# HGRN2 heads 1 to 7: two weight units are split on ScalarE and VectorE instead of GpSimd

## The chip, the cores and the metric

The kernel runs on one core of a Trainium2 chip. The metric is the device time of one execution in microseconds (us), as the median of several runs. TensorE is written PE, VectorE DVE, ScalarE ACT, GpSimd POOL and the queue that issues the transfers SP, as the profile writes them.

## The reference, cut to what matters

Two layers, each a token mixer and a gated MLP with a causal convolution, run over 1024 prompt tokens and 8 streams of 16 tokens (1152 rows in all, D = 1024). The mixer of layer 0 is HGRN2 with 8 heads:

```
proj = x @ w_in                       # columns: q | fz | i (the values v) | g (the gate)
q = silu(q)
f = lb + (1 - lb) * sigmoid(fz);  logf = log(f);  k = 1 - f
b = cumsum(logf)                      # the scan
o_t = S_t^T q_t,  S_t = diag(f_t) S_{t-1} + k_t v_t^T
out = (rms_norm(o) * norm_g * silu(g)) @ w_out
```

The mixer of layer 1 is a gated linear attention with 4 heads, and the rest is as in layer 0. Everything is in 32 bit.

## The kernel before

**Split products.** A product of 32-bit values is made of three matmuls on rounded operands (`mm3`, L770 to L772): hi times hi, hi times lo and lo times hi, where hi is the value rounded to the type `fp32r` and lo is the remainder, value minus hi. So each weight unit (a tile of 128x1024) that a transfer brings into a slot `ring_raw[s]` is first split: hi is written to `ring_hi[s]` (a copy or a multiplication by one), and then lo = raw - hi to `ring_lo[s]`, which lies at the address of `ring_raw[s]`.

**A head.** A head of HGRN2 uses four units: slot 0 holds the weights of fz (for k and f), slot 1 those of q, slots 2 and 3 together those of v and gate. Heads run in a loop: pass i (1 to 7) of each engine's loop does the projections and the scan of head i and finishes the output of head i - 1. Pass 0 and the last, pass 8, stand outside the loop. Who splits what in passes 1 to 7 before the change: slots 0 and 1 are rounded by ACT and their remainders taken by DVE, one pass ahead, in the level stretch (`round_early`, `rest_early`, L1647); slots 2 and 3 are split by POOL (`vg_units`, calling `split`, L700 and L703), as soon as the transfers for them land. SP issues those transfers when PE has done the last v/gate product of the pass before.

**The order of one pass**, as each engine's program is written:

- PE: the projection for k from slot 0 (three chunks of 384 tokens); transposes of keys (L891); state products (L912, L933); the projection for q from slot 1; the output products of the head before (L965, L967); then `MERGED`: level 0 of the scores (L1021), the v/gate products of token tiles 0 and 1, level 1, tile 2, level 2, and so on, to the last level (L1005) and tile 8. Tile 0 is the first to use slots 2 and 3.
- DVE: gate factors (L1804, L1806), `stream_values` (L1696), the chain of states (L1717), new stream states (L1737); then, for the head of this pass, f (L1546), k = 1 - f (L1549), the scan (L1563), the differences of level 0 (`sub`, L1579), q times its sigmoid in three chunks (L1637), level 0's products with k and q (`decay`, L1595, L1596), copies of the outputs (`take_o`, L1793), and the levels 1 to 6.
- ACT: the sigmoid for f in three chunks from the banks of the k projection, which waits for PE's L933; Ln; Exp of level 0; the sigmoid of q in three chunks; the squares of the outputs (`h_junk`), which wait for `take_o`; Exp of level 1, and so on. All ACT operations have L1197. Ln, Exp, Sigmoid and Sqrt are each preceded by a load of a table (ACT_TABLE_LOAD) where the function before was of another kind.

PE's level x waits for DVE's `decay(x)`, which waits for ACT's Exp of that level, which waits for DVE's `sub(x)`. `sub(0)` waits for the scan, and the scan for the Ln.

Of the kernel before, what the change touches and what calls it, by code (L numbers as in the profile page):

```python
# [62 lines left out]
HEADS_H, HEADS_G = 8, 4  # L63
# [16 lines left out]

U_H = 0
U_WH = U_H + 4 + 2 * (HEADS_H - 1)
U_F0 = U_WH + 8 - 2
U_R = U_F0 + 6 * GROUPS
U_G = U_R + 1
# [29 lines left out]
def build(nc, A, out):  # L117
# [4 lines left out]
    with ExitStack() as ctx:  # L122
# [137 lines left out]
        unit_split = sem("unit_split")  # L260
        early_hi = sem("early_hi")
        early_lo = sem("early_lo")
        tj_done = sem("tj_done")
        tj_hi = sem("tj_hi")
        tj_lo = sem("tj_lo")
# [421 lines left out]
        @block.gpsimd  # L687
        def _(pool):
            pool.wait_ge(start_dve, 1)
            pool.memset(att["h"]["a"][:, :, :], 0.0)  # L690
            pool.memset(att["h"]["qz"][:, :, :], 0.0).then_inc(start_pool, 1)

            def split(unit, slot, count, width=UNIT, by_act=0, skipped=0):
                if by_act:
                    pool.wait_ge(w_hi, by_act)
                    nc.gpsimd.tensor_tensor(ring_lo[slot][:, 0:width], ring_raw[slot][:, 0:width],
                                            ring_hi[slot][:, 0:width].bitcast(F32), ALU.subtract).then_inc(unit_split, 1)
                    return
                pool.wait_ge(slot_in[slot], count)
                nc.gpsimd.tensor_tensor(ring_hi[slot][:, 0:width], ring_raw[slot][:, 0:width],  # L700
                                        ones[:, :].to_broadcast([P, width]), ALU.mult).then_inc(unit_hi, 1)
                pool.wait_ge(unit_hi, unit + (1 - skipped))
                nc.gpsimd.tensor_tensor(ring_lo[slot][:, 0:width], ring_raw[slot][:, 0:width],  # L703
                                        ring_hi[slot][:, 0:width].bitcast(F32), ALU.subtract).then_inc(unit_split, 1)

            def add_shift(layer):

                pool.wait_ge(lnrow_in, 32 * (2 * layer + 2))
                for t in range(NT):
                    pool.wait_ge(ln_scaled, layer * NT + t + 1)  # L710
                    nc.gpsimd.tensor_tensor(tm[:, t, :], tm[:, t, :], ln_ffn[1][:, :], ALU.add).then_inc(ln_done, 1)

            def head_units(K, i, s0=0):
                for s in range(s0, K["units"]):
                    split(i * K["units"] + (K["unit0"] + s), s, slot_count(K["n"], i, s), skipped=(0 if K["n"] == "h" else 4))

            def vg_units(i):
                for s in (2, 3):
                    split(i * 2 + (U_H + s), s, slot_count("h", i, s))

            def out_units(layer, base, unit0):
                S, heads = (SIG["h"], HEADS_H) if layer == 0 else (SIG["g"], HEADS_G)

                pool.wait_ge(S["lvl_pe"].sem, S["lvl_pe"].at(heads - 1, NL - 1))
                for u, slot in enumerate(W_SLOTS[layer]):
                    split(unit0 + u, slot, 16 * (base[slot] + 1), by_act=(4 * layer + u - 3 if u >= 4 else 0), skipped=4 * layer)

            def ffn_units(base, unit0, skipped, first):
                def up(j, unit):
                    for s in range(4):  # L730
                        split(unit + s, s, (j + 1) * 16 + 16 * base[s], skipped=skipped)

                def down(j, unit):
                    for u, slot in enumerate(DOWN_SLOTS):
                        split(unit + u, slot, (j + 1) * 16 + 16 * base[slot], skipped=skipped)

                for x, slot, count in first:
                    split(unit0 + x, slot, 16 * (base[slot] + count), skipped=skipped)
                with pool.Fori(1, GROUPS) as j:
                    up(j, j * 6 + (unit0 - 2))  # L740
                    down(j - 1, j * 6 + (unit0 + 2))
                for u, slot in enumerate(DOWN_SLOTS_LAST):
                    split(unit0 + (6 * GROUPS - 2 + u), slot, 16 * (base[slot] + GROUPS + 1), skipped=skipped)

            head_units(KIND["h"], 0)
            with pool.Fori(1, HEADS_H) as i:
                vg_units(i)
            out_units(0, slot_base["wh"], U_WH)
            ffn_units(slot_base["f0"], U_F0, 4, ((2, 2, 1), (3, 3, 1)))
            split(U_R, R_SLOT, 16 * (slot_base["r"][R_SLOT] + 1), KD * RANK, skipped=4)  # L750
            split(U_G, 0, slot_count("g", 0, 0), skipped=4)
            add_shift(0)
            split(U_G + 1, 1, slot_count("g", 0, 1), skipped=4)

            pool.wait_ge(FSIG["down"].sem, DOWN_ALL)
            pool.wait_ge(ln_done, 2 * NT)
            pool.memset(att["g"]["a"][:, :, :], 0.0)
            pool.memset(att["g"]["qz"][:, :, :], 0.0).then_inc(start_pool, 1)
            head_units(KIND["g"], 0, 2)
            with pool.Fori(1, HEADS_G) as i:  # L760
                head_units(KIND["g"], i)
            out_units(1, slot_base["wg"], U_WG)
            ffn_units(slot_base["f1"], U_F1, 8, ((0, up_slot(1, 0, 0, 0), 0), (1, up_slot(1, 0, 0, 1), 0), (2, 2, 1), (3, 3, 1)))
            add_shift(1)
# [3 lines left out]
        def _(pe):  # L768
# [67 lines left out]
            def attention(K, i, first, last_):  # L836
# [1 line left out]
                S, tile = SIG[n], att[n]  # L838
                early = n == "h" and not first
                U = i * K["units"] + K["unit0"]  # L840
                vg_split = i * 2 + (U_H + 4) if early else U + K["units"]
                npj = S["kvp_pe"].per

                def wait(name, it, k):
# [134 lines left out]
                if not last_:  # L979
# [3 lines left out]
                    for what, x in order:  # L983
                        if what == "vg":
                            if x == 0:
                                pe.wait_ge(unit_split, vg_split)
                            if x < 2 and not first:
                                wait("o_add", i - 1, npj + x)
                            if x >= 2:
# [205 lines left out]
        def _(act):  # L1195
# [22 lines left out]
            def attention(K, i, first, last_):  # L1218
# [73 lines left out]
                if n == "h":  # L1292
                    if not first and not last_:
                        token_keys()
                    if not last_:
                        if not first:
                            wait("kvd_pe", i - 1, S["kvd_pe"].per)
                        def sigmoid_q(c):
                            wait("q_proj", i, c + 1)
                            activate(tile["q"][:, cols(c)], bank[SECOND_BANKS[c]][:, 0:CH], ACT.Sigmoid).then_inc(S["q_sig"].sem, 1)  # L1300

                        for c in range(NC):
                            wait("k_proj", i, c + 1)
                            activate(tile["c1"][:, cols(c)], bank[c][:, 0:CH], ACT.Sigmoid).then_inc(S["k_sig"].sem, 1)
                            if first and c < NC - 1:
                                sigmoid_q(c)
                        wait("forget", i, 1)
                        activate(tile["c0"][:, :], tile["c1"][:, :], ACT.Ln).then_inc(S["log_f"].sem, 1)
                        if first:
                            take_vg(0)  # L1310
                        level(0)
                        for c in range(NC - 1 if first else 0, NC):
                            sigmoid_q(c)
                        if first:
                            take_vg(1)
# [168 lines left out]
        def _(dve):  # L1484
# [37 lines left out]
            def attention(K, i, first, last_):  # L1522
# [20 lines left out]
                if not last_:  # L1543
                    if n == "h":
                        wait("k_sig", i, 3)
                        V.tensor_scalar(tile["c1"][:, :], tile["c1"][:, :], tile["span"][:, bass.ds(i, 1), 0],  # L1546
                                        tile["floor"][:, bass.ds(i, 1), 0], ALU.mult, ALU.add).then_inc(S["forget"].sem, 1)
                        wait("forget", i, 1)
                        V.tensor_scalar(tile["k"][:, :], tile["c1"][:, :], -1.0, 1.0, ALU.mult, ALU.add).then_inc(S["forget"].sem, 1)  # L1549
                        wait("log_f", i, 1)  # L1550
                        src = tile["c0"]
                    else:
                        for c in range(NC):
                            wait("z_abs", i, c + 1)
                            V.tensor_scalar(tile["c1"][:, cols(c)], bank[c][:, 0:CH], tile["bcol"][:, :], 0.0,
                                            ALU.add, ALU.min).then_inc(S["z_min"].sem, 1)
                        wait("z_min", i, 3)
                        wait("z_log", i, 1)
                        V.tensor_tensor(tile["c1"][:, :], tile["c1"][:, :], tile["c0"][:, :], ALU.subtract
                                        ).then_inc(S["scan_in"].sem, 1)  # L1560
                        wait("scan_in", i, 1)
                        src = tile["c1"]
# [520 lines left out]
```

## Time and profile before

| | |
|---|---|
| median of 3 runs | 2972.05 us (2970.08 to 2974.06) |
| the profiled execution, its own time | 2972.53 us |
| its span, first to last instruction | 2970.7 us |
| PE busy | 2915.5 us (98%) |
| DVE busy | 1654.6 us (56%) |
| ACT busy | 711.7 us (24%) |
| POOL busy | 913.0 us (31%) |

The HGRN2 heads take roughly the first fifth of the span; the loop's passes 1 to 7 follow one another at 72.7 us. Busy shares are means over stages; what a change costs or gives in one of them is read from the waits in that stage. Moments below are microseconds from the start of the span.

### The profile page before, as it was taken

What the parts mean: (1) busy time and instruction counts of PE and PEld (TensorE: products, weight loads), DVE (VectorE), ACT (ScalarE), POOL (GpSimd) and SP (SyncE); (2) the same over time, 40 slices, a digit from 0 to 9 for tenths busy, and PEclk for the clock granted to TensorE, in tenths of its full rate; (3) what the DMA queues carried; (4) which work ended last, traced back from release to release, by engine and by line L of the source; (5) the groups of instructions that cost most, each with busy time, mean ns of one, the idle gap of its engine ahead of it and who ended that gap; (6) DMA issues with size and microseconds to landing.
All of it is one profiled execution on the core that took longest, in us unless ns stands there. A gap on an engine that the chain in (4) does not pass through costs nothing.

```text
span 2970.7 us, 41990 instructions
## 1 busy us (share of the span) xinstructions
PE 2915.5 (98%) x16893; PEld 2706.4 (91%) x16893; DVE 1654.6 (56%) x2229; ACT 711.7 (24%) x1332; POOL 913.0 (31%) x396
## 2 busy tenths in 40 slices
PE   8999999999999999999998999999999999999998
PEld 8999999978999999999987888887899999999997
DVE  5777777776544444444465456557654444444446
ACT  4444444431111111111123334332111111111112
POOL 2111111131533333333236214213153333333324
PEclk9999999999999999999999999999999999999999
DMA  4111111131111111111022112204111111111102
GB/s 127 44 44 43 43 43 43 57 111 36 57 43 43 42 42 42 42 42 42 29 77 92 40 35 72 65 22 123 39 57 43 43 42 41 42 41 41 42 30 92
DMA packets 189918, 155.82 MB, mean 52 GB/s; under 512 B 7144, under 2 KB 173120, under 8 KB 189760
## 3 DMA queue, kind: packets, MB, share of 16 engines
q1 hardware_dynamic: 189836, 154.64, 16.8%
q8 instruction: 61, 1.00, 0.1%
q14 instruction: 21, 0.17, 0.0%
HBM read 135.34 MB, written 19.28 MB: 52 GB/s over the span
## 4 chain that ended last, share of the span: by engine, by line
PE 91%; DVE 4%; ACT 2%; issue 1%; POOL 1%; DMA 0%; POOLq 0%; SPq 0%; ACTq 0%; DVEq 0%
PE psum L770 27%; PE psum L772 27%; PE psum L771 27%; PE psum L1021 4%; PE psum L1005 1%; PE psum L804 1%; PE psum L912 1%; DVE stats L1505 1%; ACT h_junk L1197 0%; PE psum L965 0%; PE psum L891 0%; POOL ring_lo L703 0%; PE psum L967 0%; DVE tm L1955 0%; PE psum L933 0%
## 5 line engine op out<-in xcount | busy, mean ns | idle before, releaser
L700 POOL TENSOR_TENSOR ring_hi<-ring_raw,ones 128x1024 fp32r<-128x1024 f32 x181 | 388.8, 2148 | 1930.5 <-DMA ring_raw<-in_ffn_w_up 724.1
L770 PE MATMUL psum<-xt_hi,ring_hi 128*128 128x384 f32 (+1 forms) x2712 | 914.0, 337 | 13.3 <-DVE h_a L1629 4.3
L771 PE MATMUL psum<-xt_lo,ring_hi 128*128 128x384 f32 (+1 forms) x2712 | 911.5, 336 | 0.0
L772 PE MATMUL psum<-xt_hi,ring_lo 128*128 128x384 f32 (+1 forms) x2712 | 911.3, 336 | 0.0
L770 PEld LDWEIGHTS psum<-xt_hi,ring_hi 128*128 128x128 f32 (+1 forms) x2712 | 510.2, 188 | 25.8 <-issue 6.6
L771 PEld LDWEIGHTS psum<-xt_lo,ring_hi 128*128 128x128 f32 (+1 forms) x2712 | 510.3, 188 | 3.0 <-issue 0.4
L772 PEld LDWEIGHTS psum<-xt_hi,ring_lo 128*128 128x128 f32 (+1 forms) x2712 | 510.3, 188 | 2.2 <-issue 0.5
L703 POOL TENSOR_TENSOR ring_lo<-ring_raw,ring_hi 128x1024 fp32r<-128x1024 f32 x181 | 461.7, 2551 | 14.2
L770 PE MATMUL psum<-ring_hi,xt_hi 128*128 128x256 f32 (+1 forms) x1152 | 399.7, 347 | 4.9 <-POOL ring_lo L703 4.9
L772 PE MATMUL psum<-ring_hi,xt_lo 128*128 128x256 f32 (+1 forms) x1152 | 388.9, 338 | 0.0
L771 PE MATMUL psum<-ring_lo,xt_hi 128*128 128x256 f32 (+1 forms) x1152 | 388.4, 337 | 0.0
L1919 DVE TENSOR_TENSOR tm<-tm,psum 128x512 f32<-128x512 f32 x360 | 247.5, 688 | 242.4 <-PE psum L772 237.2
L770 PE MATMUL psum<-ring_hi,h_hi 128*128 128x512 f32 x792 | 309.1, 390 | 0.0
L772 PE MATMUL psum<-ring_hi,h_lo 128*128 128x512 f32 x792 | 308.8, 390 | 0.0
L771 PE MATMUL psum<-ring_lo,h_hi 128*128 128x512 f32 x792 | 308.7, 390 | 0.0
L1888 DVE TENSOR_SCALAR cv<-ax,params 128x1024 f32<-128x1024 f32 x88 | 52.8, 643 | 435.2 <-ACT ax L1197 435.2
L1197 ACT ACTIVATE ax<-psum 128x384 f32<-128x384 f32 (+2 forms) x176 | 67.5, 411 | 853.5 <-PE psum L772 853.5
L770 PEld LDWEIGHTS psum<-ring_hi,xt_hi 128*128 128x128 f32 x1152 | 219.4, 190 | 26.6 <-POOL ring_lo L703 5.3
L772 PEld LDWEIGHTS psum<-ring_hi,xt_lo 128*128 128x128 f32 x1152 | 219.0, 190 | 23.4
L771 PEld LDWEIGHTS psum<-ring_lo,xt_hi 128*128 128x128 f32 x1152 | 219.5, 191 | 21.0
L1890 DVE SCALAR_TENSOR_TENSOR cv<-ax,params,cv 128x1024 f32<-128x1024 f32 (+1 forms) x176 | 213.1, 1252 | 10.4 <-DVE cv L1888 3.2
L772 PEld LDWEIGHTS psum<-ring_hi,h_lo 128*128 128x128 f32 x792 | 148.7, 188 | 30.9
(198 smaller groups left out, 2978.2 us busy)
## 6 DMA issues: line engine op xcount, KB each, us to landing
ring_raw<-in_ffn_w_up SPq DMA_DIRECT2D x88, 512.0 KB, 3.8
ring_raw<-in_ffn_w_down SPq DMA_DIRECT2D x44, 512.0 KB, 3.9
tm<-in_x_prompt SPq DMA_DIRECT2D x16, 512.0 KB, 6.7
ring_raw<-in_hgrn_w_in SPq DMA_DIRECT2D x16, 512.0 KB, 5.3
ring_raw<-in_hgrn_w_in SPq DMA_DIRECT2D x32, 256.0 KB, 3.7
ring_raw<-in_gla_w_in SPq DMA_DIRECT2D x32, 256.0 KB, 4.1
x_scratch<-tm SPq DMA_DIRECT2D x9, 512.0 KB, 2.6
tm<-x_scratch SPq DMA_DIRECT2D x9, 512.0 KB, 6.9
```

Of the source, the lines that this page charges most:

```text
L700: nc.gpsimd.tensor_tensor(ring_hi[slot][:, 0:width], ring_raw[slot][:, 0:width], ones[:, :].to_broadcast([P, width]), ALU.mult).then_inc(u ...
L703: nc.gpsimd.tensor_tensor(ring_lo[slot][:, 0:width], ring_raw[slot][:, 0:width], ring_hi[slot][:, 0:width].bitcast(F32), ALU.subtract).the ...
L770: nc.tensor.matmul(dst, w_hi, x_hi, start=start, stop=False)
L771: nc.tensor.matmul(dst, w_hi, x_lo, start=False, stop=False)
L772: return nc.tensor.matmul(dst, w_lo, x_hi, start=False, stop=stop)
L804: last = nc.tensor.transpose(w_bank(layer, job)[:, k * P:(k + 1) * P], tm[:, t, kk * P:(kk + 1) * P], ident[:, :])
L912: last = nc.tensor.matmul(bank[b][:, x * dv:(x + 1) * dv], tile["kt"][:, c, :], tile["v"][:, c, :], start=True, stop=True)
L1021: last = nc.tensor.matmul(scores(x, t).rearrange("p (g w) -> p g w", w=m), ct[:, 0:level_keys(x)], queries, start=True, stop=True)
L1197: return nc.scalar.activation(*a, **k)
L1888: ins = V.tensor_scalar(dst, tap(0), param(f, 0), param(f, 3), ALU.mult, ALU.add)
L1890: ins = V.scalar_tensor_tensor(dst, tap(j), param(f, j), dst, ALU.mult, ALU.add)
L1919: V.tensor_tensor(x, x, bank[6 + n][:, :], ALU.add).then_inc(AD.sem, 1)
```

## The change

In passes 1 to 7, POOL's loop over `vg_units` is gone. ACT rounds the units of slots 2 and 3 between the sigmoid for f and the Ln, and DVE takes the remainders between k = 1 - f and the scan. PE's wait before tile 0 of the v/gate products is now for DVE's two remainders (`vg_lo`). Pass 0 is as before: POOL splits all four units of head 0. The constant `U_WH`, which counts POOL's splits for later waits, is adjusted to it. The transfers and the moments at which SP issues them are the same.

```diff
-U_WH = U_H + 4 + 2 * (HEADS_H - 1)
+U_WH = U_H + 4
...
-            def vg_units(i):
-                for s in (2, 3):
-                    split(i * 2 + (U_H + s), s, slot_count("h", i, s))
...
             head_units(KIND["h"], 0)
-            with pool.Fori(1, HEADS_H) as i:
-                vg_units(i)
...
@@ TensorE, before tile 0 of the v/gate products
-                                pe.wait_ge(unit_split, vg_split)
+                                if early:
+                                    pe.wait_ge(vg_lo, i * 2)
+                                else:
+                                    pe.wait_ge(unit_split, U + K["units"])
...
@@ ScalarE, behind the sigmoid for f
+                        for slot in () if first else (2, 3):
+                            act.wait_ge(slot_in[slot], slot_count("h", i, slot))
+                            activate(ring_hi[slot][:, :], ring_raw[slot][:, :], ACT.Copy).then_inc(vg_hi, 1)
                         wait("forget", i, 1)
                         activate(tile["c0"][:, :], tile["c1"][:, :], ACT.Ln).then_inc(S["log_f"].sem, 1)
...
@@ VectorE
                         V.tensor_scalar(tile["k"][:, :], tile["c1"][:, :], -1.0, 1.0, ALU.mult, ALU.add).then_inc(S["forget"].sem, 1)
+                        for slot in () if first else (2, 3):
+                            dve.wait_ge(vg_hi, i * 2 + (slot - 3))
+                            V.tensor_tensor(ring_lo[slot][:, :], ring_raw[slot][:, :], ring_hi[slot][:, :].bitcast(F32), ALU.subtract
+                                            ).then_inc(vg_lo, 1)
                         wait("log_f", i, 1)
```

## Rows read from the trace of the kernel before

**Rows 1.** Busy time by stretch, first and last of six passes; columns are named.

```profile
core 0: us, PE busy (x) PEld busy (x) DVE busy (x) ACT busy (x) POOL busy (x), PEclk, DMA share, GB/s
108.75:181.40 72.65, 72.23 (x559) 70.73 (x559) 51.76 (x76) 34.71 (x72) 10.37 (x4) 1.00 0.16 45
...
472.12:544.78 72.66, 72.24 (x560) 70.74 (x559) 51.53 (x76) 34.59 (x72) 10.09 (x4) 1.00 0.16 44
```

**Rows 2.** Waits from 100 to 650 us: who for whom, us, times, longest.

```profile
PEld psum L1021 <- DVE h_c L1596: 4.4, 7, 0.6
...
PE psum L1021 <- DVE h_c L1596: 2.9, 7, 0.4
```

**Rows 3.** Timeline of PE: start us, us, instruction (count), idle before it.

```profile
343.70 1.15 PE L1021 MATMUL psum<-h_c 128*68 128x64 f32 x16
...
350.37 0.28 PE L772 MATMUL psum<-ring_hi,xt_lo 128*128 128x256 f32 x1
```

**Rows 4.** Chain that ended last, 324 to 353 us: the piece that it ends in.

```profile
351.07 1.57 PE psum L1021 x16
```

**Rows 5.** Timeline of DVE in the same pass.

```profile
331.97 0.76 DVE L1549 TENSOR_SCALAR h_k<-h_c 128x1152 f32<-128x1152 f32 x1
333.17 2.56 DVE L1563 TENSOR_TENSOR_SCAN h_b<-keep,h_c 128x1152 f32<-128x1152 uint8 x1 [0.44 <-ACT h_c L1197]
335.76 1.22 DVE L1579 TENSOR_TENSOR h_c<-h_b 128x1024 f32<-128x1024 f32 x1
340.00 1.63 DVE L1637 TENSOR_TENSOR h_q<-psum,h_q 128x384 f32<-128x384 f32 x3 [3.02 <-ACT h_q L1197]
341.77 0.69 DVE L1595 TENSOR_TENSOR h_c<-h_c,h_k 128x512 f32<-128x512 f32 x1
342.38 0.69 DVE L1596 TENSOR_TENSOR h_c<-h_c,h_q 128x512 f32<-128x512 f32 x1
...
350.33 0.68 DVE L1596 TENSOR_TENSOR h_c<-h_c,h_q 128x512 f32<-128x512 f32 x1
...
360.47 1.22 DVE L1647 TENSOR_TENSOR ring_lo<-ring_raw,ring_hi 128x1024 fp32r<-128x1024 f32 x1
361.60 0.76 DVE L1595 TENSOR_TENSOR h_c<-h_c,h_k 128x576 f32<-128x576 f32 x1
```

**Rows 6.** Timeline of ACT in the same pass.

```profile
329.25 1.28 ACT L1197 ACT_TABLE_LOAD   x1
331.97 1.17 ACT L1197 ACTIVATE h_c<-h_c 128x1152 f32<-128x1152 f32 x1 [1.43 <-DVE h_c L1546]
...
337.02 1.15 ACT L1197 ACTIVATE h_c<-h_c 128x512 f32<-128x512 f32 x2 [2.58 <-DVE h_c L1579]
338.19 1.28 ACT L1197 ACT_TABLE_LOAD   x1
339.48 0.88 ACT L1197 ACTIVATE h_q<-psum 128x384 f32<-128x384 f32 x2
340.56 0.49 ACT L1197 ACTIVATE h_q<-psum 128x384 f32<-128x384 f32 x1 [0.20 <-PE psum L772]
...
347.24 1.28 ACT L1197 ACT_TABLE_LOAD   x1
...
353.56 1.06 ACT L1197 ACTIVATE ring_hi<-ring_raw 128x1024 fp32r<-128x1024 f32 x1
```

**Rows 7.** Timeline of POOL: the splits for the pass that begins at 399.45.

```profile
387.05 2.53 POOL L700 TENSOR_TENSOR ring_hi<-ring_raw,ones 128x1024 fp32r<-128x1024 f32 x1 [62.38 <-DMA ring_raw<-in_hgrn_w_in]
...
394.97 2.37 POOL L703 TENSOR_TENSOR ring_lo<-ring_raw,ring_hi 128x1024 fp32r<-128x1024 f32 x1
```

**Rows 8.** Timeline of DVE: L1696 in pass 1, then three operations of later passes.

```profile
105.94 0.69 DVE L1696 TENSOR_TENSOR h_vz<-h_v,own_h 128x512 f32<-128x512 f32 x1 [4.54 <-PE psum L891]
...
345.64 1.35 DVE L1814 TENSOR_TENSOR tm<-tm,h_v 128x1152 f32 x1
...
387.86 2.93 DVE L1806 TENSOR_TENSOR tm<-tm,h_norm 128x1152 f32 x1
396.64 1.25 DVE L1696 TENSOR_TENSOR h_vz<-h_v,own_h 128x512 f32<-128x512 f32 x1 [5.85 <-PE psum L891]
```

More of the change, by code:

```diff
@@ L262, in build @@
         early_lo = sem("early_lo")
+        vg_hi = sem("vg_hi")
+        vg_lo = sem("vg_lo")
         tj_done = sem("tj_done")
@@ L840, in attention @@
                 U = i * K["units"] + K["unit0"]
-                vg_split = i * 2 + (U_H + 4) if early else U + K["units"]
                 npj = S["kvp_pe"].per
```

## The prediction

> **What bounds the kernel now.** I read the busy time of the passes first, then the waits of PE, then the timelines of one pass, and last the chain that ended last. In each of six passes of 72.7 us PE is busy for 72.2 us at full clock [rows 1]: PE sets the pace, and whatever doesn't make PE wait costs nothing. PE's own waits say where other engines touch it. There is one place that counts in every pass, seven times in all: the score products of L1021 wait for DVE's L1596, 0.4 us on the matmul side and 0.6 on the weight side [rows 2]. The timeline shows which level that is. Level 0 starts at 343.70, and its operand was ready at 342.38 + 0.69 = 343.07, so it doesn't wait [rows 3, 5]. PE then does tiles 0 and 1 of v/gate, the last matmul of which ends at 350.37 + 0.28 = 350.65. Level 1 starts only at 351.07, right behind the DVE product that ends at 350.33 + 0.68 = 351.01 [rows 3 to 5]. So level 1 is released by DVE and has no slack at all, and level 0 has 343.70 - 343.07 = 0.63 us of it.
>
> The reader should follow this chain back from level 1, for it goes through the place of the change. Exp of level 1 stands behind the table load at 347.24, which stands behind the squares, which began with the output copies that DVE makes right behind `decay(0)` at 343.07 [rows 5, 6]. `decay(0)` starts at 341.77, behind the third chunk of q's sigmoid at 340.56, and that chunk waited 0.20 us for PE [rows 5, 6]. The first two chunks didn't wait: they started at 339.48, at the end of the table load of 338.19, behind the Exp of 337.02. That Exp waited for `sub(0)` (335.76), which stood right behind the scan (333.17), and the scan waited 0.44 us for the Ln [rows 5, 6]. From the scan to level 1 there is only one cushion: the wait of the third chunk for PE.
>
> **The change part by part.**
>
> *Removed from POOL.* Four operations in each of 7 passes, 10.1 us a pass [rows 1]. Nobody waits for them: the last remainder ends at 394.97 + 2.37 = 397.34 [rows 7], and the first v/gate product of that pass comes about where this pass has it, behind level 0 at 343.70 + 1.15, plus a period of 72.7, so about 417.5. Gain: 0.
>
> *Added to ACT.* Two copies of 128x1024, 1.06 us each [rows 6]. The transfers are no issue: POOL's last remainder, which needs both units, ends at 397.34 , and ACT's place is behind the sigmoid, which ends at 329.25 + 72.7 = 401.9 [rows 6, 7]. The sigmoid's end is 329.25, and table load and Ln follow with 1.43 us idle between them. With both copies the Ln can start at 329.25 + 1.28 + 2 x 1.06 = 332.65 instead of 331.97, and ends at 333.82 instead of 333.14. Alone that would move the scan by 0.7 us. It is hidden behind the next part, and costs nothing in the sum. The two `vg_hi` waits of DVE are over by 329.25 + 2.12 = 331.4 (or 332.65 if the table load is put ahead of the copies), before DVE comes to them.
>
> *Added to DVE.* Two subtractions of L1647's form. One takes 1.22 us, and from its start to the next start is 361.60 - 360.47 = 1.13 us [rows 5], since consecutive operations overlap by about 0.08. They stand between k = 1 - f, which ends at 331.97 + 0.76 = 332.73, and the scan. The scan so starts at 332.73 - 0.08 + 2 x 1.13 = 334.91 instead of 333.17: 1.74 us later. The 0.44 us that DVE used to wait for the Ln are already used up in this figure. That the price of L1647 was taken in another place is the only transfer I make; shape, types and engine are the same. The bounds: 1.13 us each (no start cost) and 1.35 us each, the slowest two-input operation of 1152 elements next to it [rows 8]; I take 1.13.
>
> *What is queued behind.* `sub(0)`, Exp of level 0, the table load and q's sigmoid all move by the 1.74 us: the first chunk of the sigmoid starts at 341.22. Two chunks take 0.88 us and one 0.49, so chunks start 0.39 us apart, and the third starts at 342.00 instead of 340.56. That is 1.44 us later: the cushion, 0.30 us from start to start (0.20 of it shown as wait), is gone. `decay(0)` ends 1.44 us later, at 344.51. PE's level 0 then starts at about 344.6 instead of 343.70, a new stall of 0.9 us. The output copies, squares, table load, Exp and `decay(1)` move by the same 1.44 us, so level 1 starts at 352.5 instead of 351.07. PE's tiles 0 and 1 ended 0.9 later, so its wait there grows from 0.42 to about 0.95. From level 1 on all engines are late by the same amount, and none has anything to make up against. The next pass starts its DVE part from PE's state products, so it is late by 1.44 and adds its own.
>
> *Sum:* 7 passes x 1.44 = 10.1 us. Against the profiled execution's own 2972.53 us (span 2970.7) this gives 2982.6; that execution is 0.5 us over the median, so the prediction for the median is 2972.05 + 10.1 = 2982.1 us.
>
> *Table sets.* Copies stand behind Exp in the level stretch without a load between them [rows 6], so I add none. If the copies did want a load of their own, 1.28 us, the Ln would end at 335.10, and the scan would wait 0.2 us more, 1.3 us in seven passes.
>
> **The rivals.**
>
> *A. Relief of DVE cancels it (not slower).* While POOL works, DVE is slower: L1806 takes 2.93 us where an operation of the same size without POOL takes 1.35, and L1696 takes 1.25 us against 0.69 in pass 1 [rows 7, 8]. Without POOL DVE gets back 1.58 + 0.56 = 2.1 us a pass. If that lay on the path it would outweigh the 1.44, and the sum would be bounded by PE's idle time, 72.65 - 72.23 = 0.42 us x 7 = 2.9 us of gain: 2969.1 us. It decides from the point at which relief on the path exceeds 1.44 us a pass. Against it: between L1806 and L1696 DVE waits 5.85 us for PE [rows 8], and the relief of L1696 falls ahead of a state chain that PE releases. By this I give it little. The Trainium skill states the rule behind it (GPSIMD Engine Reference, Specifications): GpSimd and VectorE share their SBUF interfaces, and a Vector instruction with two SBUF inputs is disturbed. Its Engine selection section would also send elementwise work to VectorE as the faster engine. The trace agrees with both; read alone, they promise a gain here.
>
> *B. The idle time takes it (no change).* DVE waits 3.02 us for q's sigmoid and ACT 2.58 us for `sub(0)` [rows 5, 6], more than the 2.27 us added. If these were free time the result would be 2972 us. Against it: both are waits inside the chain that the scan starts. They move with it, they don't shrink. Only the 0.3 us in front of the third chunk is against PE.
>
> *C. Both stalls add (slower still).* If level 1 is late by its own 1.44 on top of the 0.9 at level 0, a pass costs 2.3 us, and the time is 2972.05 + 16.4 = 2988.4 us. It needs something on the way from `decay(0)` to level 1 that waits for PE's work behind level 0. The copies need only output products, which PE does before level 0, so I see none.
>
> **How the numbers follow.** Forecast 0.83, A 0.04, B 0.06, C 0.07. The likeliest case alone reaches from 7 x 1.3 = 9.1 (a little more cushion) to 7 x (1.74 + 2 x 0.22) = 15.3 us at the upper bound of the subtraction with no cushion, most of it below 12. I put the range at 2979.5 to 2986.5 us, which leaves out A, B and C. A difference under 0.2%, 5.9 us, can't be told from none for this kernel. Faster by more would need 0.85 us a pass, more than PE's 0.42 us of idle time, so I keep 0.02 for what the rows don't show. Within 0.2%: A and B less that 0.02, and a forecast that is cushioned almost by half (0.01): 0.09. Slower: the rest of the forecast and C, 0.89.
>
> **What the profile after would show.** Passes of 74.1 us with PE's busy time unchanged at 72.2; PE's L1021 waiting for L1596 twice a pass, about 0.9 us each; no wait of the scan for the Ln; two L1647-like subtractions of 1.2 us directly ahead of the scan; the scan to level 1 as far apart as now less 0.3 us; L1806 at 1.4 us and a longer DVE idle time ahead of L1696. The prediction is wrong if the wait ahead of the scan or q's sigmoid turns out to have more room, or if level 0 keeps its start relative to the end of the output products.

## Result and profile after

The changed kernel takes 2981.95 us (median of 8 runs, 2978.53 to 2982.96), the kernel before 2972.28 us beside it (8 runs, 2970.08 to 2974.07). The ratio is 1.003, with a 95% interval of 1.0019 to 1.0041. It is slower by 9.7 us; 2982.1 us were predicted. The profiled execution of the changed kernel took 2978.53 us (span 2976.7), 3.4 us under its median. Why it is that much under is part of the account below.

Busy time between the scans of passes 1 and 2 and of passes 6 and 7, of the changed kernel:

```profile
core 0: us, PE busy (x) PEld busy (x) DVE busy (x) ACT busy (x) POOL busy (x), PEclk, DMA share, GB/s
113.09:187.38 74.29, 72.47 (x559) 70.77 (x558) 51.32 (x79) 36.36 (x74) 0.00 (x0) 1.00 0.16 44
484.53:558.82 74.29, 72.47 (x559) 70.78 (x558) 51.29 (x79) 36.39 (x74) 0.00 (x0) 1.00 0.16 43
```

A pass takes 74.29 us instead of 72.67 [rows 1]. PE's busy time is nearly the same, POOL does nothing. DVE has two more operations of 1.2 us each and is yet no busier (51.3 us against 51.5 to 51.8), because it no longer works beside POOL (L1812 takes 1.36 us where L1806 took 2.93). So a busy sum that falls says nothing about the time.

PE's waits from 100 to 650 us, changed kernel, the answers to [rows 2]:

```profile
PEld psum L1020 <- DVE h_c L1602: 15.4, 14, 1.2
...
PE psum L1020 <- DVE h_c L1602: 12.7, 14, 1.0
```

There are fourteen waits where there were seven: level 0 waits now too. The timeline of PE in pass 4 shows both, 0.85 us and 0.96 us on the matmul side:

```profile
345.75 1.20 PE L1020 MATMUL psum<-h_c 128*68 128x64 f32 x16 [0.85 <-DVE h_c L1602]
...
353.71 0.47 PE L1020 MATMUL psum<-h_c 128*96 128x64 f32 x3 [0.96 <-DVE h_c L1602]
```

DVE in the same pass, the answers to [rows 5]:

```profile
333.01 0.76 DVE L1551 TENSOR_SCALAR h_k<-h_c 128x1152 f32<-128x1152 f32 x1
333.68 2.35 DVE L1554 TENSOR_TENSOR ring_lo<-ring_raw,ring_hi 128x1024 fp32r<-128x1024 f32 x2
335.95 2.55 DVE L1569 TENSOR_TENSOR_SCAN h_b<-keep,h_c 128x1152 f32<-128x1152 uint8 x1
338.54 1.23 DVE L1585 TENSOR_TENSOR h_c<-h_b 128x1024 f32<-128x1024 f32 x1
342.79 1.49 DVE L1643 TENSOR_TENSOR h_q<-psum,h_q 128x384 f32<-128x384 f32 x3 [3.02 <-ACT h_q L1196]
344.40 0.69 DVE L1601 TENSOR_TENSOR h_c<-h_c,h_k 128x512 f32<-128x512 f32 x1
```

and ACT, the answers to [rows 6]:

```profile
330.14 2.02 ACT L1196 ACTIVATE ring_hi<-ring_raw 128x1024 fp32r<-128x1024 f32 x2
332.18 1.28 ACT L1196 ACT_TABLE_LOAD   x1
333.47 1.17 ACT L1196 ACTIVATE h_c<-h_c 128x1152 f32<-128x1152 f32 x1
...
339.80 1.15 ACT L1196 ACTIVATE h_c<-h_c 128x512 f32<-128x512 f32 x2 [3.86 <-DVE h_c L1585]
...
342.26 1.25 ACT L1196 ACTIVATE h_q<-psum 128x384 f32<-128x384 f32 x3
```

Take k = 1 - f as the zero of both timelines, since it starts 7.26 us after L912/L908 in both. The scan starts 335.95 - 333.01 = 2.94 us behind it, where it was 333.17 - 331.97 = 1.20: later by 1.74 us, as predicted. The Ln ends at 334.64, 1.3 us ahead of the scan: ACT's copies are covered. DVE's idle time of 3.02 us ahead of q's multiplications is exactly what it was, and ACT's wait for `sub(0)` has grown from 2.58 to 3.86 us. Idle time inside the chain moved with it and took nothing up.

**A gain that happens once.** The first scan of the loop (pass 1) is at 113.09 us, 2.1 us earlier than before (115.16), though its own 1.74 us are in it. Part of it is older: the scan of pass 0 is 1.62 us earlier (42.99 against 44.61), in a stretch that the change doesn't touch. The rest lies at the passage from pass 0 to pass 1. DVE there, before:

```profile
90.00 2.66 DVE L1679 TENSOR_TENSOR h_qh<-h_q,h_e 128x1152 f32<-128x1152 f32 x1
...
93.82 1.14 DVE L1683 COPY h_qz<-h_qh 128x128 f32<-128x128 f32 x1
```

and after:

```profile
88.38 1.36 DVE L1685 TENSOR_TENSOR h_qh<-h_q,h_e 128x1152 f32<-128x1152 f32 x1
...
90.88 0.25 DVE L1689 COPY h_qz<-h_qh 128x128 f32<-128x128 f32 x1
```

Before, POOL began to split the units of pass 1 at 89.56, beside the qh product:

```profile
89.56 1.89 POOL L700 TENSOR_TENSOR ring_hi<-ring_raw,ones 128x1024 fp32r<-128x1024 f32 x1 [57.13 <-DMA ring_raw<-in_hgrn_w_in]
91.53 3.35 POOL L703 TENSOR_TENSOR ring_lo<-ring_raw,ring_hi 128x1024 fp32r<-128x1024 f32 x1
```

Behind that product DVE places the last scores, and for them PE's projection of pass 1 waits, 4.3 us before and 3.0 us after:

```profile
94.08 0.69 PE L770 MATMUL psum<-xt_hi,ring_hi 128*128 128x384 f32 x1 [4.32 <-DVE h_a L1629]
```

```profile
91.13 0.69 PE L767 MATMUL psum<-xt_hi,ring_hi 128*128 128x384 f32 x1 [3.00 <-DVE h_a L1635]
```

In the later passes this wait doesn't exist, since PE still has output work of its own to do. Behind the wait PE runs slower for a while in both traces. Before, and after, in stretches of 2 us from the moment at which PE resumes:

```profile
94.08:96.08 2.00, 2.00 (x6) 2.00 (x7) 2.00 (x2) 0.00 (x0) 2.00 (x2) 0.50 0.03 8
96.08:98.08 2.00, 2.00 (x7) 2.00 (x7) 1.97 (x2) 0.00 (x0) 1.92 (x2) 0.50 0.00 0
98.08:100.08 2.00, 2.00 (x11) 2.00 (x11) 2.00 (x1) 0.00 (x0) 2.00 (x1) 0.78 0.00 0
```

```profile
91.13:93.13 2.00, 2.00 (x6) 2.00 (x7) 1.97 (x2) 0.00 (x0) 0.00 (x0) 0.50 0.04 8
93.13:95.13 2.00, 2.00 (x10) 2.00 (x10) 0.60 (x1) 0.00 (x0) 0.00 (x0) 0.74 0.00 0
```

The granted clock is at half, 1.2 GHz, and back at 2.4 GHz sooner in the second trace: from the resuming matmul to L891 (after: L887) it takes 10.67 us before and 9.81 us after.

The account of the two profiled executions, from milestones: ahead of the first scan -1.62; from there to the scan of pass 1 -0.45, which is +1.74 for the scan, -1.32 for the wait and -0.87 for the clock; scans 1 to 7 (436.03 to 445.73) +9.70; the rest of the kernel (2419.51 to 2417.92) -1.59. Together +6.0 us, the difference of their spans. What of this belongs to the change, and what to the execution, the experiments had to say.

### The profile page after: what moved, and what is told of

Same layout as the page of the kernel before. It is cut to its first block, busy times and chain, and to the rows that moved or that the text cites. A ratio compares the mean times of both kernels' runs of the same rounds, so it can differ in the third digit from the quotient of the medians.

```text
span 2976.7 us, 41961 instructions
## 1 busy us (share of the span) xinstructions
PE 2914.2 (98%) x16893; PEld 2704.3 (91%) x16893; DVE 1648.6 (55%) x2243; ACT 724.3 (24%) x1346; POOL 840.6 (28%) x368
## 4 chain that ended last, share of the span: by engine, by line
PE 88%; DVE 7%; ACT 2%; issue 2%; POOL 1%; DMA 0%; POOLq 0%; SPq 0%; DVEq 0%; ACTq 0%
PE psum L767 26%; PE psum L769 26%; PE psum L768 26%; PE psum L1020 4%; PE psum L1004 1%; PE psum L801 1%; PE psum L908 1%; DVE h_chain L1723 1%; DVE h_b L1569 1%; DVE ring_lo L1554 1%; DVE stats L1507 1%; ACT h_c L1196 1%; ACT L1196 0%; DVE h_s L1743 0%; ACT h_junk L1196 0%
## 5 line engine op out<-in xcount | busy, mean ns | idle before, releaser
L703 POOL TENSOR_TENSOR ring_hi<-ring_raw,ones 128x1024 fp32r<-128x1024 f32 (+1 forms) x167 | 356.2, 2133 | 2009.9 <-DMA ring_raw<-in_ffn_w_up 726.7
L706 POOL TENSOR_TENSOR ring_lo<-ring_raw,ring_hi 128x1024 fp32r<-128x1024 f32 (+1 forms) x167 | 421.7, 2525 | 13.1
L1896 DVE SCALAR_TENSOR_TENSOR cv<-ax,params,cv 128x1024 f32<-128x1024 f32 (+1 forms) x176 | 213.1, 1252 | 10.4 <-DVE cv L1894 3.7
```

Source lines behind the costliest of these rows:

```text
L1896: ins = V.scalar_tensor_tensor(dst, tap(j), param(f, j), dst, ALU.mult, ALU.add)
```

## The experiments

Passes are measured from scan to scan, as the mean of passes 1 to 6. Within a trace passes agree within 0.05 us (E9 is the exception), and between the two traces of one kernel their means agree within 0.02 us, far better than whole times do, so the argument goes by the passes. Medians stand beside the median of the kernel before from the same chip: 2973.07 us (27 runs) for the first four, 2972.57 us (28 runs) for the next four, 2971.95 us (7 runs) for the ninth.

**E1, the same work inside the idle time.**

```diff
@@ ScalarE
                         wait("forget", i, 1)
                         activate(tile["c0"][:, :], tile["c1"][:, :], ACT.Ln).then_inc(S["log_f"].sem, 1)
+                        for slot in () if first else (2, 3):
+                            act.wait_ge(slot_in[slot], slot_count("h", i, slot))
+                            activate(ring_hi[slot][:, :], ring_raw[slot][:, :], ACT.Copy).then_inc(vg_hi, 1)
...
@@ VectorE
                     sub(0)
                     if n == "h":
+                        for slot in () if first else (2, 3):
+                            dve.wait_ge(vg_hi, i * 2 + (slot - 3))
+                            V.tensor_tensor(ring_lo[slot][:, :], ring_raw[slot][:, :], ring_hi[slot][:, :].bitcast(F32), ALU.subtract
+                                            ).then_inc(vg_lo, 1)
```

> The same four operations on the same engines, a few instructions later: ACT's copies between the Ln and Exp of level 0, DVE's remainders between sub(0) and q's multiplications, where DVE waits 3.0 us and ACT 3.9 us in the changed kernel. Theory 'place': only work ahead of the scan delays level 0, so a pass takes 72.67 us again, PE's L1021/L1020 waits return to one a pass (0.4 us), and the once-only gain at the first pass (2.2 us, from DVE without GpSimd beside it) stays: 2972.3 - 2.2 = 2970.1 us. Rival 'engine': it is the extra work on DVE and ACT that costs, wherever it stands: about 2982 us and passes of 74.3 us.

Measured: 2971.14 us, ratio 0.9992 (0.9983 to 1.0001); passes of 72.69 us. DVE in pass 4, and under it ACT:

```profile
335.85 1.23 DVE L1581 TENSOR_TENSOR h_c<-h_b 128x1024 f32<-128x1024 f32 x1
336.99 2.35 DVE L1639 TENSOR_TENSOR ring_lo<-ring_raw,ring_hi 128x1024 fp32r<-128x1024 f32 x2
340.11 1.60 DVE L1643 TENSOR_TENSOR h_q<-psum,h_q 128x384 f32<-128x384 f32 x3 [0.76 <-ACT h_q L1196]
```

```profile
333.13 1.99 ACT L1196 ACTIVATE ring_hi<-ring_raw 128x1024 fp32r<-128x1024 f32 x2
335.14 1.28 ACT L1196 ACT_TABLE_LOAD   x1
337.11 1.16 ACT L1196 ACTIVATE h_c<-h_c 128x512 f32<-128x512 f32 x2 [0.69 <-DVE h_c L1581]
```

The subtractions take the same 2.35 us, but now out of the 3.02 us of waiting, of which 0.76 are left. The same work on the same engines costs 1.6 us a pass ahead of the scan and nothing one step behind it. The rival "engine" falls.

**E2, the same work at the start of the pass.** ACT's copies stand behind the gate's sigmoid, DVE's subtractions between `gate(K, p)` and `stream_values(K, p)`.

> The same four operations at the start of the pass: ACT's copies behind the gate's sigmoid, DVE's remainders behind the gate factors and ahead of stream_values, where DVE waits 7.5 us for PE and ACT 9.9 us. Theory 'place': passes of 72.67 us, 2970.1 us. If DVE work that early pushed stream_values or the state chain, the pass would grow by what the remainders exceed 7.5 us, which is nothing (2.3 us). Rival 'engine': about 2982 us.

Measured: 2971.79 us, ratio 0.9997 (0.9988 to 1.0006); passes of 72.69 us. As E1. The copies wait there 0.7 and 1.2 us for the transfers, which nobody behind them feels: DVE still waits 5.09 us for PE ahead of L1703.

**E3, remainders alone ahead of the scan.** ACT's copies are taken out, and POOL's loop rounds both units:

```diff
+            with pool.Fori(1, HEADS_H) as i:
+                for s in (2, 3):
+                    pool.wait_ge(slot_in[s], slot_count("h", i, s))
+                    nc.gpsimd.tensor_tensor(ring_hi[s][:, :], ring_raw[s][:, :], ones[:, :].to_broadcast([P, UNIT]), ALU.mult).then_inc(vg_hi, 1)
```

> GpSimd rounds both units (as before the change), DVE takes the remainders ahead of the scan (as in the changed kernel), ACT does nothing new. Theory: DVE's two subtractions carry the whole cost of a pass and ACT's copies are hidden, so a pass takes 74.3 us as in the changed kernel. GpSimd's rounding still runs beside DVE's qh product at the first pass, so part of the once-only gain is lost: 2982 to 2984 us. Rival: the copies on ACT carry a part (Ln 0.7 us later), then a pass takes 73.6 us or less, about 2977 us.

Measured: 2983.75 us, ratio 1.0039 (1.0026 to 1.0053); passes of 74.31 us. DVE's subtractions carry the whole cost of a pass, ACT's copies none. At the first pass the qh product is at 2.64 us and PE's wait at 4.3 us again, as expected of POOL beside it, and the kernel is 10.7 us slower than the kernel before beside it, the changed one 9.7.

**E4, the kernel before with POOL held.**

```diff
             with pool.Fori(1, HEADS_H) as i:
+                pool.wait_ge(SIG["h"]["qz"].sem, SIG["h"]["qz"].at(i - 1, 1))
                 vg_units(i)
```

> The kernel before, with one added wait: in each pass GpSimd begins its splits only when DVE has written qz. Nothing else is changed, all splits stay on GpSimd. Theory: the once-only gain of the changed kernel at the first pass is DVE's qh product (2.66 us beside GpSimd, 1.36 without), on which PE's first projection chunk depends, and the slower clock behind that longer wait; so holding GpSimd back gives the same 2.2 us: 2970.1 us, with passes of 72.67 us as before. Rival: the difference at the first pass is chance between executions (transfers at the start), then 2972.3 us and L1679 stays at 2.66 us or PE's wait at 4.3 us.

Measured: 2970.43 us, ratio 0.9990 (0.9981 to 0.9999); passes of 72.69 us. The qh product takes 1.36 us and PE waits 3.0 us, with all splits on POOL. So the shorter wait is an effect of where POOL works. The time from PE's resuming to L891, however, was 11.25 us, longer than in the kernel before: of the 2.2 us expected the trace shows a gain of 0.75 between the scans of pass 0 and pass 1.

**E5, the squares behind Exp of level 1, in the kernel before.** It asks whether level 1 is really the end of a chain without slack.

```diff
-                if not first:
+                late_squares = n == "h" and not first and not last_
+                if not first and not late_squares:
                     squares()
...
                     level(t + 1)
+                    if late_squares and t == 0:
+                        squares()
                     take_vg(t + ahead)
```

> The kernel before, with ACT's nine squares of the output moved from ahead of Exp of level 1 to behind it (ahead of the take of v/gate tile 0), in passes 1 to 7. Theory: level 1 has no slack because its chain runs through the output copies, the squares, the table load and the Exp; with the squares (3.5 us) out of the chain PE's 0.42 us wait at level 1 goes and nothing else changes: passes of 72.25 us, 2972.3 - 2.9 = 2969.4 us. Rival: the wait comes back at level 2, since ACT is now 3.5 us later with tile 0: same time as before.

Measured: 2965.61 us, ratio 0.9978 (0.9969 to 0.9987); passes of 72.01 us. The wait of PE for `decay` is gone at all levels, and none came up at level 2. Removing it gave 0.66 us a pass, more than the 0.42 expected. The matmul's idle time of 0.43 us understates the stall, which the weight loads show as 0.6 us [rows 2]: level 1 now starts 6.79 us behind level 0 instead of 7.37, and its sixteen matmuls take 1.49 us instead of 1.57. PE is busy for all of the 72.01 us of a pass, so 0.2 us of the stall stood in PE's busy time of 72.2 us.

**E6, the same move in the changed kernel.**

> The changed kernel with the same move of the squares. Theory: of the two stalls in a pass only the one at level 0 (1.0 us) stays, since level 1 now has 3.5 us of room: passes of 72.25 + 1.0 = 73.25 us, so 7 x 1.04 = 7.3 us below the changed kernel: 2982.0 - 7.3 = 2974.7 us. Rival: the delay of the scan reaches level 1 by another way (through sub(1) or the apply of the gate on DVE): then passes stay near 74.3 us.

Measured: 2970.38 us, ratio 0.9996 (0.9987 to 1.0005); passes of 73.10 us. One wait a pass is left:

```profile
PEld psum L1020 <- DVE h_c L1605: 7.3, 7, 1.1
...
PE psum L1020 <- DVE h_c L1605: 6.0, 7, 0.9
```

That is level 0's. It costs 73.10 - 72.01 = 1.09 us a pass, and level 1's stall costs 74.29 - 73.10 = 1.19 us, where it cost 0.66 us before (E5). So the one delay of the scan is paid in two places, 1.09 us at level 0 and 1.19 - 0.66 = 0.53 us at level 1, together 1.62.

**E7, E1 and E5 together.**

> The splits on ACT and DVE inside the idle time (as in e1_inside) and the squares moved: both gains together if the theory holds: passes of 72.25 us and the once-only 2.2 us: 2972.3 - 2.9 - 2.2 = 2967.2 us. Rival: the two share the same idle time of ACT and DVE and do not add; then 2970.

Measured: 2963.95 us, ratio 0.9973 (0.9960 to 0.9985); passes of 72.01 us. This is the fastest kernel of the study, 18 us under the changed one, with POOL free in the passes. The move of the squares brings it 0.66 us a pass as in E5, and the splits cost nothing.

**E8, half a dose.** Slot 2 is split on ACT and DVE ahead of the scan, slot 3 on POOL; PE waits for both.

```diff
-                        for slot in () if first else (2, 3):
+                        for slot in () if first else (2,):
...
+            with pool.Fori(1, HEADS_H) as i:
+                split(i + (U_H + 3), 3, slot_count("h", i, 3))
```

> A half dose: slot 2 is rounded on ACT and its remainder taken on DVE ahead of the scan as in the changed kernel, slot 3 is split on GpSimd as before. Theory: the scan moves by one subtraction less the 0.44 us that it waited for the Ln, 0.6 to 0.7 us, of which the cushion before q's multiplications takes 0.14: a pass is 0.5 us longer, 73.15 us, and 7 x 0.5 = 3.4 us over the kernel before, less what part of the once-only gain remains (GpSimd still works beside DVE for half as long): 2974 to 2976 us. Rival: cost in proportion to the added work, half of 1.61 us a pass: 73.5 us, 2978 us.

Measured: 2972.26 us, ratio 0.9997 (0.9987 to 1.0006); passes of 73.15 us. The first subtraction costs 0.48 us a pass, the second 1.14. The cost isn't in proportion. Of the first one's 1.13 us, 0.52 lie in the gap between k = 1 - f and the scan that the wait for the Ln had left: the scan starts 1.81 us behind the start of k instead of 1.20, which is 0.61 later. The cushion of 0.15 us (below) takes part of that and leaves 0.46. The second is covered by nothing, and costs its full 1.13 us from start to start.

**E9, rounding alone.** ACT rounds ahead of the Ln, POOL takes the remainders (`vg_lo`) as soon as each copy is done.

> ACT rounds both units ahead of the Ln as in the changed kernel, GpSimd takes the remainders, which it so begins beside DVE's f, k and scan. Theory A, hand-offs alone: the Ln ends 0.7 us later, so the scan starts 0.7 us later and, less the cushion of 0.14 us, a pass is 0.55 us longer: 73.2 us, 2975 us. Theory B, DVE is also slowed by GpSimd beside it: the product L1679 takes 2.66 instead of 1.36 us beside it, so of scan, sub(0) and k at least sub(0) would take up to 1.3 us longer: passes of up to 74.6 us, 2985 us. Which it is shows in the durations of the scan and of sub(0), 2.56 and 1.22 us now.

Measured: 2989.99 us, ratio 1.0060 (1.0043 to 1.0077); passes of 75.58 us in the mean. The slowest of all, and by neither of the two operations that I named. DVE in pass 4, and under it POOL:

```profile
335.05 2.20 DVE L1552 TENSOR_SCALAR h_c<-h_c,h_span,h_floor 128x1152 f32<-128x1152 f32 x1
337.29 2.84 DVE L1555 TENSOR_SCALAR h_k<-h_c 128x1152 f32<-128x1152 f32 x1
340.05 2.54 DVE L1569 TENSOR_TENSOR_SCAN h_b<-keep,h_c 128x1152 f32<-128x1152 uint8 x1
342.63 1.23 DVE L1585 TENSOR_TENSOR h_c<-h_b 128x1024 f32<-128x1024 f32 x1
```

```profile
334.24 5.27 POOL L748 TENSOR_TENSOR ring_lo<-ring_raw,ring_hi 128x1024 fp32r<-128x1024 f32 x2 [70.49 <-ACT ring_hi L1200]
```

f takes 2.20 us instead of 0.87 and k 2.84 instead of 0.76; scan and `sub(0)`, behind POOL's end at 339.51, are unchanged. Theory B was right in kind (DVE slows beside POOL), and wrong about the victims and the size. The slowing of the two operations, 3.4 us, is twice what a pass lost in the changed kernel. The passes of this trace aren't equal: the first three take 75.7 to 75.8 us at a granted clock of 0.98, the last three 75.4 us at 1.00.

**E10 and E11, both kernels once more, unchanged.**

> The kernel before, unchanged, once more. It shows how far the stretch ahead of the first scan, PE's slower clock behind its wait in pass 1, and the rest of the kernel differ between executions of one kernel. Expected: passes of 72.67 us again, the wait of 4.3 us again; the time for which the clock stays at the lower level may differ by 1.5 us, as may the moment of the first scan (42.9 to 46.1 us in ten traces).

> The changed kernel, unchanged, once more, for the same purpose. Expected: passes of 74.29 us and a wait of 3.0 us again. If the lower clock behind the wait lasts as long as in the traces in which the stretch gained 0.7 us instead of 2.2 us, then 1.5 us of the once-only gain is chance and 1.3 us of shorter wait is the part that the change brings.

Measured: 2971.18 and 2978.88 us; passes of 72.68 and 74.27 us; waits of 4.4 and 3.0 us. From PE's resuming to L891 or L887 it took 10.57 us in the kernel before (10.67 in its first trace) and 11.29 us in the changed one (9.81 in its first). All traces by the length of the wait: 10.67, 10.57, 10.87, 10.01 behind the waits of 4.3 us, and 9.81, 11.29, 11.17, 11.26, 11.25, 11.10, 9.78, 9.85, 8.43 behind those of 3.0 us. The means are 10.5 and 10.4. So the stretch in which the clock can be low differs by up to 2.9 us between executions and doesn't follow the change; the 1.3 us of shorter wait do.

## Why the prediction was right

- **PE bounds, and level 1 has no slack:** shown by E5, in which a shorter chain gave 0.66 us a pass.
- **POOL's splits are off the path in the loop:** right for passes 2 to 7, wrong at the first. See below.
- **ACT's copies are hidden, no table load is added:** shown by E3 (74.31 us a pass without them) and by the timeline, where one load stands ahead of the Ln as before.
- **The scan is late by 1.74 us:** measured 1.74.
- **The cushion of 0.30 us:** mis-sized. It was 0.15 us: from the scan to `decay(0)` 341.77 - 333.17 = 8.60 us before and 344.40 - 335.95 = 8.45 after. I counted the wait of q's third sigmoid for PE as free. But with all three sigmoids ready in a row, DVE's three multiplications follow each other at 0.47 us and become the slower link (1.49 us in one piece). Half of the cushion went there. A pass so lost 1.62 us instead of 1.44, and seven passes 11.3 us instead of 10.1.
- **The stalls at levels 0 and 1:** predicted 0.9 and 0.95, measured 0.85 and 0.96 as the matmuls show them, and worth 1.09 and 1.19 us when they are taken away (E6, E5).
- **Rival A (relief of DVE) has happened at one place.** I priced L1806 and L1696, which stand ahead of a long wait, and didn't look at pass 1, where POOL's first splits run beside the qh product and PE waits for what comes behind it. The gain is 1.3 us once, shown by E4 with all splits left on POOL. The bound that I gave for a gain in the loop, PE's idle time of 0.42 us a pass, was too low as well: E5 gained 0.66. The Trainium skill's row that GpSimd and VectorE share their SBUF interfaces (GPSIMD Engine Reference, Specifications) agrees with this: the qh product, with two SBUF inputs, takes 2.66 us beside POOL and 1.36 without. E9's f and k, with one input, go from 0.87 to 2.20 us and from 0.76 to 2.84 us. For such an instruction the row names contention only in a 2-port performance mode, and no trace here shows in which mode the two ran.
- **Rival B (idle time takes it)** fell: DVE's wait was 3.02 us before and after. **Rival C (both stalls add)** fell in its price: the two stalls together cost the delay of the chain once.

The sum with the measured sizes is 11.3 - 1.3 = 10.0 us; the medians differ by 9.7. Two errors of opposite sign, +1.2 and -1.3, hid each other in the predicted 10.1. The difference of the two profiled executions, 6.0 us, is no measure of the change: 1.6 us lie ahead of the first scan (42.9 to 46.1 us in the traces), 0.9 in the clock behind PE's wait, 1.6 in the rest of the kernel, of which the scan's own shift ahead of pass 7 explains 0.1.

Open: with passes and the once-only 1.3 us, E5, E6, E7 and E8 should stand 4.6 us under, 1.7 over, 5.9 under and 2.0 over the kernel before. The medians are 7.0 under, 2.2 under, 8.6 under and 0.3 under, each 2.3 to 3.9 us lower; for E5 and E7 that is inside the interval, for E6 and E8 just outside it. All four ran on one chip, on which the kernel before wasn't profiled. The traces do show where whole executions differ. Compared instruction by instruction on DVE, against the kernel before, they differ most in the stretch from about 1000 to 1540 us behind the scan of pass 7: in it the second trace of the kernel before is 0.1 us longer, the changed kernel 1.5 us shorter in one trace and 4.2 us in the other, E6 5.5 us shorter. That stretch is outside the change, and the granted clock in it falls to half at times that differ between traces. From 1500 to 1700, 1700 to 1900 and 1900 to 2100 us it is 0.97, 0.99 and 0.97 in the kernel before, and 0.97, 1.00 and 0.99 in E6. In three traces, the second one of the changed kernel among them (0.79 from 628 to 636 us), the clock also falls soon behind pass 7, which costs 1.4 to 1.6 us. Whether this also explains the four medians isn't shown.

## What to carry to other kernels

Ask of an idle time which side it faces. An engine that waits for the bounding engine has time to give; one that waits for its own neighbour inside a chain gives nothing to work that is put ahead of the chain, and has room, as long as the gap lasts, for work that is put right into it (2.3 of 3.02 us in E1). Price the first and the last pass of a loop on their own: there an operation that is covered in every other pass can be the one that the bounding engine waits for. And compare passes, not whole executions, where the effect is a fraction of a per cent.

## What was unexpected of the hardware

- What POOL costs a DVE operation beside it followed, in these traces, how long POOL's running operation still had to go. The disturbed operation ends a fixed time behind POOL's: in the kernel before the qh product 1.21 us (91.45 and 92.66), L1806 also 1.21 us (389.58 and 390.79), L1696 0.55 us (397.34 and 397.89), the copy to `h_qz` 0.08 us (94.88 and 94.97); f and k in E9 0.62 us each (336.64 and 337.26, 339.51 and 340.13). That is what each takes alone (1.36, 1.36, 0.69, 0.25, 0.87 and 0.76 us) less 0.14 to 0.25 us. So f and k aren't hit harder for having one input: POOL's operation had more left. That DVE stands still until POOL's operation is done is my reading; the rows show the ends alone. It goes both ways: POOL's subtraction that began beside the qh product took 3.35 us instead of 2.37. The state updates from psum, 0.34 us each, aren't slowed beside POOL in E9.
- One kernel can have PE's clock low for different times at the same place: from resuming behind a 3.0 us wait to the same later instruction, 9.81 and 11.29 us in two traces of the changed kernel, and 8.43 us in E9, where the granted clock stayed at full:

```profile
91.14:93.14 2.00, 2.00 (x11) 2.00 (x12) 1.97 (x2) 0.00 (x0) 0.00 (x0) 1.00 0.04 8
93.14:95.14 2.00, 2.00 (x13) 2.00 (x13) 0.60 (x1) 0.00 (x0) 0.00 (x0) 1.00 0.00 0
```
